# A hybrid S5 and RG-LRU layer on eight cores: the S5 set-up reordered, and gate units, GLU and decay moved between its stages

### What does this kernel compute?

```python
proj = rmsnorm(x, ln_g) @ w_in
u_a, z_a, u_b, z_b, g_a, g_b = split(proj)       # 512, 512, 1024, 1024, 1024, 1024 columns
# branch A: S5, 32 groups of 16 channels with 64 complex states each
y_a, s5_new = s5_mixer(u_a, ...)                 # Re(C h) + D u, h by a linear recurrence over tokens
y_a = gelu(y_a)
y_a = y_a * sigmoid(y_a @ w_glu + b_glu)         # the GLU
p_a = (y_a * silu(z_a)) @ w_pa
# branch B: causal convolution of width 4, then the RG-LRU
xc, conv_new = causal_conv(u_b, conv_buf, conv_w, conv_b)
r, i = sigmoid(xc @ wa + ba), sigmoid(xc @ wx + bx)     # block-diagonal
log_a = -8 * r * softplus(-lam)
g = sqrt(max(-expm1(2 * log_a), 0)) * (i * xc)
h[t] = exp(log_a)[t] * h[t-1] + g[t]
p_b = (h * silu(z_b)) @ w_pb
out = rmsnorm(x + (sigmoid(g_a) * p_a + sigmoid(g_b) * p_b) @ w_out, final_gain)
```

### What does the change do?

1. The transposed S5 input matrices `Gz` (and the mask `dmask`) move from the buffer that `z` writes to rows of `szb` (the gate of branch B) that are written only later, so `z` need not wait for `kv`. `bct` of the first half goes ahead of the last norm, and `kv` behind the first `z`.
2. The softplus of `lam` and the halved biases are computed among the first operations of VectorE. The weight loads 4 to 7 wait for all 17 norm blocks, not for 10.
3. `glu` is cut into two halves of two column blocks each; the third unit's halves are done inside `rec` 2 and 3.
4. 9 units of the SiLU gate of branch B come before the RG-LRU and 15 inside it (before: 16 and 8); in steps 4 to 7 the first of them (`zq`) goes on TensorE ahead of the others.
5. `decay` follows `exp` at once, ahead of `sqrt`, and all casts of the conv result are on VectorE (before: that of the middle unit of every chunk was on ScalarE).

```diff
+ZBS = 9
+ZCS = (2, 1, 1, 2, 2, 2, 3, 2)
...
     yield "norm", 7, 2
+    yield "bct", 0, 0
+    yield "bct", 1, 0
     yield "norm", 8, 2
-    for q in range(4):
-        yield "bct", q, 0
+    yield "z", 0, 0
+    yield "bct", 2, 0
+    yield "bct", 3, 0
     yield "kv", 0, 0
-    yield "z", 0, 0
...
+    yield "z", 1, 0
+    yield "ua", 0, 2
+    yield "ua", 1, 2
     for q in range(4):
         yield "toep", q, 0
+    yield "z", 0, 1
...
+    yield "y", 0, 0
+    yield "z", 1, 1
     yield "za", 0, 0
-    yield "z", 1, 0
...
+    yield "glu", 0, 0
+    yield "z", 0, 2
+    yield "y", 1, 1
+    yield "shout", 0, 1
+    yield "za", 3, 1
     for i in range(4):
         yield "za", i, 2
...
+    yield "glu", 1, 0
     yield "z", 1, 2
-    yield from zbs(5, 9)
     yield "y", 0, 2
-    yield from zbs(9, 12)
+    yield from zb_at("zb", 0, ZBS)
     yield "glu", 0, 1
     yield "ub", 0, 0
+    yield "ub", 0, 1
     yield "y", 1, 2
     yield "shout", 0, 2
-    yield from zbs(12, 14)
-    yield "ub", 0, 1
-    yield from zbs(14, 16)
     yield "gate", 0, 0
     yield "ub", 0, 2
-    yield "cast", 0, 1
     yield "gate", 0, 1
     yield "rec", 0, 0
+    yield "glu", 1, 1
+    n = ZBS
     for j in range(1, 9):
         if j < 8:
             yield "ub", j, 0
         yield "gate", j - 1, 2
         yield "exp", j - 1, 0
+        yield "decay", j - 1, 0
         if j < 8:
             yield "ub", j, 1
         yield "ga", j - 1, 0
         yield "sqrt", j - 1, 0
-        if j < 5:
-            for n in (14 + 2 * j, 15 + 2 * j):
-                yield "zc", n // 3, n % 3
-        if j == 1:
-            yield "glu", 0, 2
+        if j in (2, 3):
+            yield from zb_at("zc", n, n + ZCS[j - 1])
+            yield "ub", j, 2
+            yield "glu", j - 2, 2
+        elif j < 8:
+            yield from zb_at("zq", n, n + 1)
+            yield "ub", j, 2
+            yield from zb_at("zc", n, n + ZCS[j - 1])
+        else:
+            yield from zb_at("zc", n, n + ZCS[j - 1])
+        n += ZCS[j - 1]
         if j < 8:
-            yield "ub", j, 2
             yield "gate", j, 0
-            yield "cast", j, 1
         yield "ga", j - 1, 1
         if j < 8:
             yield "gate", j, 1
         yield "rec", j, 0
-        yield "decay", j - 1, 0
         yield "ga", j - 1, 2
...
+    Gz = [ybz_w[:, 2048 * r:2048 * r + 2048].rearrange("p (a b c) -> p a b c", a=16, b=8) for r in range(2)]
     A = Arena(ybz_w, 4224)
     junk = [A.take([128, D], BF16) for _ in range(2)]
     TA, TB = (A.take([128, 8, 8, 16]) for _ in range(2))
+    dmask = A.take([128, 512])
...
     A = Arena(R[:, T_off:T_end])
-    Gz = [A.take([128, 16, 8, 16]) for _ in range(2)]
     PWre, PWim = (A.take([128, 16, NK]) for _ in range(2))
     Bre, Bim = (A.take([128, 16, 16]) for _ in range(2))
-    dmask = A.take([128, 512])
...
                 if n3 == 0:
                     e.wait_ge(s_wab, 32)
-                if u == 1:
-                    e.wait_ge(s_xcm, k + 1)
-                else:
-                    e.wait_ge(s_xcb, 2 * k + 1 + u // 2)
+                e.wait_ge(s_xcb, n3 + 1)
...
             elif stage == "bct":
+                if k == 0:
+                    e.wait_ge(s_ch, 1)
                 e.wait_ge(s_s, side[stage, k, u, 0] + 1)
...
+        def glu(k, u):
+            yz = sza[:, :, NT * u:NT * u + NT]
+            if k == 0:
+                e.wait_ge(s_ya[u], 128)
+                e.wait_ge(s_za, 4 * u + 4)
+                e.tensor_tensor(out=yz.rearrange("p i (t c) -> p i t c", t=8), in0=ua[u].rearrange("p t i c -> p i t c"),
+                                in1=yz.rearrange("p i (t c) -> p i t c", t=8), op=ALU.mult).then_inc(s_gtm, 1)
+            e.wait_ge(s_gtm, u + 1)
+            for q in range(2):
+                e.wait_ge(s_gsg, 4 * u + 2 * k + q + 1)
+                o = two(yz[:, 2 * k + q, :])
+                e.scalar_tensor_tensor(out=o, in0=halves(ss(("glu", k, u, q))), scalar=1.0, in1=o, op0=ALU.add, op1=ALU.mult).then_inc(s_yg, 1)
...
                 tap(1, 2)
                 tap(2, 0)
+                cast(1)
+                if k in (2, 3):
+                    glu(k - 2, 2)
                 tap(2, 1)
...
-        e.wait_ge(s_xb, 10)
+        e.wait_ge(s_xb, NBLK)
         for n in range(4, RING):
             load(n)
```

More of the change, by code:

```diff
@@ L67, in put, with zb_at @@
             self.prior = (sem, 1)
+ZBS = 9
+ZCS = (2, 1, 1, 2, 2, 2, 3, 2)
+def zb_at(stage, a, b):
+    for n in range(a, b):
+        yield stage, n // 3, n % 3
 def plan():
@@ L88, in plan @@
     yield "norm", 7, 2
+    yield "bct", 0, 0
+    yield "bct", 1, 0
     yield "norm", 8, 2
-    for q in range(4):
-        yield "bct", q, 0
+    yield "z", 0, 0
+    yield "bct", 2, 0
+    yield "bct", 3, 0
     yield "kv", 0, 0
-    yield "z", 0, 0
-    for i in range(4):
-        yield "ua", i, 2
-    yield "shin", 0, 2
+    yield "z", 1, 0
+    yield "ua", 0, 2
+    yield "ua", 1, 2
     for q in range(4):
         yield "toep", q, 0
-    yield "za", 0, 0
-    yield "z", 1, 0
[L101 to L106, removed]
+    yield "z", 0, 1
+    yield "ua", 2, 2
+    yield "ua", 3, 2
+    yield "shin", 0, 2
+    yield "y", 0, 0
+    yield "z", 1, 1
+    yield "za", 0, 0
+    yield "za", 1, 0
     yield "y", 1, 0
     yield "shout", 0, 0
-    yield "z", 1, 1
+    yield "za", 2, 0
+    yield "za", 3, 0
+    yield "y", 0, 1
+    yield "za", 0, 1
+    yield "za", 1, 1
+    yield "za", 2, 1
+    yield "glu", 0, 0
[3 more added lines that the diff above has]
+    yield "za", 3, 1
     for i in range(4):
         yield "za", i, 2
[L112 to L118, removed]
+    yield "glu", 1, 0
     yield "z", 1, 2
-    yield from zbs(5, 9)
     yield "y", 0, 2
-    yield from zbs(9, 12)
+    yield from zb_at("zb", 0, ZBS)
     yield "glu", 0, 1
     yield "ub", 0, 0
+    yield "ub", 0, 1
     yield "y", 1, 2
     yield "shout", 0, 2
-    yield from zbs(12, 14)
-    yield "ub", 0, 1
-    yield from zbs(14, 16)
     yield "gate", 0, 0
     yield "ub", 0, 2
-    yield "cast", 0, 1
     yield "gate", 0, 1
     yield "rec", 0, 0
+    yield "glu", 1, 1
+    n = ZBS
     for j in range(1, 9):
@@ L166, in plan @@
         yield "out", b, 0
-def zbs(a, b):
-    for n in range(a, b):
-        yield "zb", n // 3, n % 3
 FRONT = ("norm", "ua", "za", "zb", "ub", "merge", "out")
@@ L187, in tables @@
         names = {"merge": ["gb", "pa", "pb"]}.get(stage, [stage])
-        if stage == "zc":
+        if stage in ("zq", "zc"):
             names = ["zb"]
@@ L192, in tables @@
                 ring.append((name, k))
-        parts = {"bct": 1, "kv": 1, "toep": 1, "z": 2, "y": 2, "glu": 4, "gate": 2, "ga": 1, "zc": 1, "merge": 2}.get(stage, 0)
+        if stage == "zq":
+            stage = "zc"
+        parts = {"bct": 1, "kv": 1, "toep": 1, "z": 2, "y": 2, "glu": 2, "gate": 2, "ga": 1, "zc": 1, "merge": 2}.get(stage, 0)
         for q in range(parts):
-            side[stage, k, u, q] = ns
-            ns += 1
+            if (stage, k, u, q) not in side:
+                side[stage, k, u, q] = ns
+                ns += 1
     return front, side, ring
@@ L387, in gated @@
         return ss(key).rearrange("p (b x) -> p b x", b=2)[:, :, 0:wide(u)]
+    s_fvl = sem("fvl")
     s_par, s_ln, s_small, s_mid = (sem(n) for n in ("par", "lnl", "smalls", "mid"))
@@ L410, in build_program @@
         sem(n) for n in ("zd", "z1", "v", "spf", "spd", "ge", "gsgd", "gtmd", "yg"))
-    s_ub, s_hp, s_cv, s_xcb, s_xcm, s_r, s_i, s_a2, s_a, s_q, s_g1, s_gg, s_gap, s_scan, s_yb, s_hst = (
-        sem(n) for n in ("ubd", "hp", "cv", "xcbd", "xcmd", "r", "i", "a2d", "a", "q", "g1", "ggd", "gapd", "scan", "ybd", "hstd"))
+    s_ub, s_hp, s_cv, s_xcb, s_r, s_i, s_a2, s_a, s_q, s_g1, s_gg, s_gap, s_scan, s_yb, s_hst = (
+        sem(n) for n in ("ubd", "hp", "cv", "xcbd", "r", "i", "a2d", "a", "q", "g1", "ggd", "gapd", "scan", "ybd", "hstd"))
     s_tgb, s_ma, s_mb, s_mT, s_wo, s_fg = (sem(n) for n in ("tgb", "mad", "mbd", "mTd", "wo", "fgd"))
@@ L431, in build_program @@
             fdone.append((s_zb, n + 1))
-        elif stage == "zc":
-            sdone.append((s_zb, n + 1))
+        elif stage in ("zq", "zc"):
+            if side["zc", k, u, 0] == len(sdone):
+                sdone.append((s_zb, n + 1))
         elif stage == "ub":
@@ L453, in build_program @@
         elif stage == "glu":
-            sdone += [(s_yg, 4 * u + q + 1) for q in range(4)]
+            sdone += [(s_yg, 4 * u + 2 * k + q + 1) for q in range(2)]
         elif stage == "gate":
@@ L546, in win @@
             return m
+        zahead = set()
         e.wait_ge(s_id, 16)
@@ L564, in pe @@
                 win(stage, k, u, bank_ab(key)).then_inc(s_f, 1)
-            elif stage in ("ga", "zc"):
-                win("zb" if stage == "zc" else stage, k, u, bank_cd((stage, k, u, 0))).then_inc(s_s, 1)
+            elif stage == "ga":
+                win(stage, k, u, bank_cd((stage, k, u, 0))).then_inc(s_s, 1)
```

(64 more changed lines are left out.)

### What did one profiled run look like?

How to read it: one execution, slowest core, us unless ns; L and a number is a source line. 1 busy time by engine, 2 the same in 40 slices (tenths; PEclk the granted TensorE clock), 3 DMA queues, 4 the chain that set the end, 5 groups by cost and what they waited for, 6 DMA issues and landing times.

```text
span 698.4 us, 10493 instructions; the slowest of 8 cores (693.0 to 698.4 us)
## 1 busy us (share of the span) xinstructions
PE 546.5 (78%) x3808; PEld 339.8 (49%) x3808; DVE 448.0 (64%) x592; ACT 333.3 (48%) x416; POOL 57.9 (8%) x94
## 2 busy tenths in 40 slices
PE   0386499996299887698886768767999999999882
PEld 0254395664166554365553434344666666644331
DVE  2898818999856421887797796695444444456554
ACT  3666824544045557398888577671111111134332
POOL 3010002000000000011021011012000300000000
PEclk9998759999599989899999989898999999999997
DMA  8858405544024310010221010106322752015732
GB/s 200 230 160 184 107 2 83 122 92 69 1 65 65 84 31 0 1 31 1 46 45 21 11 23 10 22 8 182 84 38 39 120 107 46 31 61 224 241 122 106
DMA packets 26466, 54.43 MB, mean 78 GB/s; under 512 B 3792, under 2 KB 11120, under 8 KB 26416
## 3 DMA queue, kind: packets, MB, share of 16 engines
q1 hardware_dynamic: 15648, 35.82, 16.5%
q0 software_dynamic: 10048, 17.35, 15.8%
q10 hardware_dynamic: 720, 0.60, 0.4%
HBM read 57.43 MB, written 13.14 MB: 101 GB/s over the span
## 4 chain that ended last, share of the span: by engine, by line
PE 48%; DVE 21%; ACT 13%; issue 13%; DMA 3%; DVEq 1%; ACTq 0%; SPq 0%
PE slot L544 21%; PE slot L684 9%; PE slot L576 7%; PE slot L675 4%; ACT ybz_w L861 2%; DVE R L1108 2%; ACT R L818 2%; DMA R<-x_all 2%; PE slot L647 2%; DVE R L1180 2%; PE slot L660 1%; DVE R L1146 1%; DVE R L1057 1%; DVE R L1058 1%; DMA small<-kvec_h 1%
## 5 line engine op out<-in xcount | busy, mean ns | idle before, releaser
L544 PE MATMUL slot<-hT,ring 128*128 128x352 bf16 x1536 | 250.9, 322 | 27.6 <-ACT R L818 18.5
L544 PEld LDWEIGHTS slot<-hT,ring 128*128 128x128 bf16 x1536 | 151.8, 100 | 118.8 <-issue 35.6
L1108 DVE SCALAR_TENSOR_TENSOR R<-slot,fvec,R 128x704 f32<-128x704 f32 (+1 forms) x72 | 67.6, 951 | 22.1 <-ACT halo L808 11.4
L576 PE MATMUL slot<-hT,ring 128*128 128x356 bf16 (+2 forms) x384 | 67.6, 334 | 16.3 <-DVE R L1108 16.3
L852 ACT ACTIVATE R<-slot 128x704 bf16<-128x704 f32 x24 | 18.2, 757 | 123.0 <-PE slot L544 115.9
L684 PE MATMUL slot<-ybz_w,ring 128*128 128x352 bf16 x384 | 63.3, 320 | 7.7 <-DVE ybz_w L1151 7.7
L694 PE MATMUL slot<-R 128*128 128x512 bf16 (+1 forms) x272 | 60.8, 379 | 8.1 <-DVE R L1180 5.0
L576 PEld LDWEIGHTS slot<-hT,ring 128*128 128x128 bf16 x384 | 39.7, 104 | 40.7 <-issue 18.7
L684 PEld LDWEIGHTS slot<-ybz_w,ring 128*128 128x128 bf16 x384 | 38.2, 100 | 28.9 <-issue 8.0
L1163 DVE SCALAR_TENSOR_TENSOR R<-R,slot 128x352 f32<-128x352 bf16 x48 | 22.9, 518 | 39.1 <-PE slot L675 38.7
L694 PEld LDWEIGHTS slot<-R 128*128 128x128 bf16 (+1 forms) x272 | 26.0, 98 | 42.3 <-issue 13.2
(11 more groups left out here) (171 smaller groups left out, 764.7 us busy)
## 6 DMA issues: line engine op xcount, KB each, us to landing
R<-x_all SPq DMA_DIRECT2D x25, 512.0 KB, 5.1
ring<-w_in_h POOLq DMA_DIRECT2D x40, 256.0 KB, 5.3
y_all<-R SPq DMA_DIRECT2D x9, 512.0 KB, 2.7
d_u<-R SPq DMA_DIRECT2D x3, 704.0 KB, 7.4
R<-d_u SPq DMA_DIRECT2D x24, 88.0 KB, 3.0
d_y<-R SPq DMA_DIRECT2D x3, 704.0 KB, 3.4
R<-d_y SPq DMA_DIRECT2D x24, 88.0 KB, 4.0
ring<-w_pb_h POOLq DMA_DIRECT2D x8, 256.0 KB, 3.9
```

Of the source, the lines that this page charges most:

```text
L544: m = e.matmul(out[:, 512 * h:512 * h + HB], lhsT=w[:, kk, :], rhs=hT[:, kk, t0:t0 + HB], start=kk == 0, stop=kk == 7)
L576: m = e.matmul(out[:, 512 * h:512 * h + cols], lhsT=w[:, kk, :], rhs=hT[:, kk, t0:t0 + cols], start=kk == 0, stop=kk == 7)
L1108: e.scalar_tensor_tensor(out=o, in0=tap_in(("ub", k, v), v, w), scalar=cw[w], in1=o, op0=ALU.mult, op1=ALU.add).then_inc(s_cv, 1)
```

### How fast was the old version?

| | us |
|---|---|
| median of 3 runs (700.14 to 701.43) | 700.57 |
| the profiled execution's own time | 699.92 |
| its span on the slowest core | 698.4 |
| TensorE busy (PE) | 546.5 |
| VectorE busy (DVE) | 448.0 |
| ScalarE busy (ACT) | 333.3 |
| GpSimd busy (POOL) | 57.9 |

### Faster or slower?

New time over old: 1.0036, so close to no change.

| | before | after |
|---|---|---|
| median, us | 700.86 | 703.67 |
| ratio of the times, with its 95% interval | | 1.0036 [1.0022, 1.0051] |
| span of the profiled execution, us | 698.4 | 700.8 |

A forecast was written before the change was run, and what follows sets the result against it. No engine was held to be full where the change acts; a chain between TensorE, ScalarE and VectorE was the limit. Terms -22 -12 -6 -9, with 4 back for new waits, gave -45: 655.5 us, range 638 to 682.

The forecast's parts named there:

- The S5 half steps start 22 us earlier: S5 start: first half step starts when the sine tables are ready, near 86 us, about 22 us earlier; the lead holds.
- the 5 feared: Norms: the early softplus may delay them by some 5 us; later weight loads give about as much back.
- Seven gate units leave the stretch behind the half steps, 12 us: Behind the half steps: seven gate units and the first recurrence step's 17 us of TensorE work, perhaps 12 us gained.
- The GLU of the third unit out of the first step, 6 us; 5 us in the later ones: Last GLU block, split and moved out of the first RG-LRU step: 6 us gained, 5 us charged in the RG-LRU.
- Steps of 24.3 us, since the early decay removes a wait of 30.1 us in all: RG-LRU: 24.3 us a step, moved units fit idle TensorE time, VectorE's 30.1 us wait for the decay's exponential ends.
- 9 to win down to the merge: RG-LRU steps up to the merge: 175 us in all, GLU included, instead of 184.2, 9 less.
- Casts on VectorE, 0.53 us a step: RG-LRU steps: VectorE's added casts cost 0.53 us a step, set against the gain.
- The strongest way to a slower time: All seven RG-LRU steps stretch to 30.2 us, 27 us more; only the start's 22 us arrive: 706 us; slower, chance 0.05.
- the 4 us set aside for new waits: Whole sum: 4 us given back for new waits.

### Why was the prediction wrong?

The forecast was 655.5 us, 45 less than before; the kernel took 703.67 us, a ratio of 1.0036 [1.0022, 1.0051]. The main cause of the slower time is the order of work inside an RG-LRU step, in two places. The decay early on ScalarE puts 2.16 us, and the exp table's load of 1.28 us, ahead of the eviction that VectorE's conv taps wait for. And one gate unit, or more, behind the step's last conv unit delays the SiLU that frees the PSUM slot of the next gate. With the decay alone put back the kernel took 696.64 us, with the units' order alone put back 697.54, with both 686.07: 17.6 us less than the changed kernel, and 2.1% faster than the kernel before. Either of the two taken away makes the kernel faster than before; only together they turn the gain of the other parts into a loss. Not all of what the RG-LRU lost is theirs: its six steps from the second `exp` to the last took 154.3 us before, 182.5 in the changed kernel and 164.1 with both put back, so 18.4 of the 28.1 us lost there are the two orders, and the other 9.7 remain with both put back, where the two steps that took over the third unit's GLU are 12.7 us longer than two without it. The early decay alone, put into the kernel before, made that 1.18% slower.

Point by point:

- *The S5 half steps start 22 us earlier.* Right in mechanism, a little too large: 18.0 us at the first scan (115.5 to 97.5 us) and 14.7 at the last (208.1 to 193.3). That the half steps follow each other at 15 us was misread: it holds for the first five of before (15.0 to 15.9 us apart), but the sixth came 31.1 us behind the fifth, and in the changed kernel the last two gaps are 24.5 and 23.5 us, with VectorE waiting up to 5.7 us for the GLU's block between the half steps. The first half step started not with the sine tables but at 91.69 us, right behind VectorE's last matrix preparation at 90.23. The softplus ahead of the first norm let that norm's first operation start at 23.2 us instead of 18.4, and the last at 74.4 instead of 71.0: so 3.4 us of the 5 feared were there. What the later weight loads give by themselves was not tried.
- *Seven gate units leave the stretch behind the half steps, 12 us.* Wrong: nothing was gained there. From the last half step's scan to the first `exp` it was 53.7 us before and 54.6 after. The premise was right, that TensorE is the limit there: seven units put back cost 16.9 us, 2.4 each. The mistake was where the seven came from. In TensorE's order 11 units stood behind the last half step before and 9 after; the other five were taken from ahead of it, where TensorE had waited up to 12.7 us at once for VectorE. And of the 11, more than two had already run when the scan of the last half step started at 208.1 us, so that about as many were left as now. The nine ran as one block of 24.0 us, 2.67 each at a granted clock of 0.90; before, four ran in 9.77 us, 2.44 each, at 1.00. An average over 44.4 us of busy TensorE hid which units stood on which side.
- *The GLU of the third unit out of the first step, 6 us; 5 us in the later ones.* The first step became 11.9 us shorter (40.7 to 28.8), more than forecast, and 17.1 (to 23.7) with both orders put back. In the steps that took the GLU over it costs 12.7 us (31.5 and 30.4 against 24.6 us, in the kernel with both orders put back). It was moved, not saved. The 5 us counted VectorE's work alone; the GLU also holds the side slots, and with both orders put back TensorE waited 7.3 us in all, in four waits, until VectorE had read them.
- *Steps of 24.3 us, since the early decay removes a wait of 30.1 us in all.* This is the step of the forecast that failed most. The wait went, as forecast. But in the six steps from the second `exp` to the last the conv taps waited 41.4 us for ScalarE's eviction, and those steps took 182.5 us instead of 154.3: 28.1 us lost, where the forecast had 9 to win down to the merge. The wait that vanished had not set the length of the step: taken away by the early decay alone, in the kernel before, the steps with two gate units grew from 24.6 to between 27.2 and 28.3 us. It stood late in the step, where the decay and its table load filled ScalarE's idle time. Moved forward in ScalarE's order, the decay charges its 2.16 us to all that stands behind it there.
- *Casts on VectorE, 0.53 us a step.* Harmless: with one in three back on ScalarE the time was the same (696.51 against 696.64 us, both with the decay put back).
- *The strongest way to a slower time: more users of the two side slots stretch all steps to 30.2 us, 706 us.* Near in effect, with steps of 28.4 to 33.7 us, and in the slots half right: TensorE waited up to 4.0 us for a slot behind the SiLU. But the number of users did not do it. With the same 15 units in the steps, in another order and the decay late, the steps with two of them and no GLU were 24.3 to 24.6 us. It was given 1 chance in 20, from busy shares that could not tell an order.

Even with both orders put back the kernel is at 686.07 us, not at 655.5: 30.6 us more. Up to the first `exp` it is 12.5 us ahead of the kernel before, where the forecast had 34 (22 and 12): 21.5 short. The first step gives 17.1 where 6 were forecast. From the second `exp` to the merge 9 were to be won and 15.5 are lost: 9.7 in the six steps, where the two with the GLU cost 12.7 us and the one with three gate units took 28.7 us, and 5.8 behind the last `exp` (28.5 us against 22.8 before). That is 34.9 us in all, and the 4 us set aside for new waits come off it. The stretch behind the last `exp` is where the early decay is of use: it took 23.0 us with the decay early and the same gate units in it, and VectorE's scan started 11.3 us behind `exp` instead of 17.4, where it had to wait 6.40 us for the decay. From these rows I estimate that the decay late in all steps but the last would give some 5.5 us more, about 680 us; it was not tried.

The table load itself bears on this. The Trainium skill, page "ScalarE: Activation LUTs", section "What ACT_TABLE_LOAD costs", gives about 1283 ns for it and a drain of about 1380 ns more at each switch of sets. This trace agrees with the first (1.28 us at every load) and not with the second: `exp` starts at 371.75 us behind a load that started at 370.45, 1.30 us later, and the load started at once behind the tanh before it. The trace decides: a switch in this chain costs 1.3 us. A step with gate units has three loads before and after; what changed is that one of them came onto the chain.

### What carries over to other kernels?

A wait that a move removes is worth only what the next path leaves. Before moving an operation in an in-order queue, list what stands behind it in its new place and which of that is waited for. Busy shares of a stage say that work would fit, not that it fits in a given order: compare the step's milestones (here `exp` to eviction, and `exp` to the next gate) instead. And work taken out of a stage counts only on the side of its last dependency where its engine is the limit.

### What did the runs show of the hardware?

TensorE's granted clock fell in the steps with the long gaps. In the steps of 24.6 us it was 1.00; it was 1.00 also in the steps of 27 us with two gate units and no GLU that either order put back alone gave; in the changed kernel's six steps, where both orders add up, it was 0.85 to 0.94. After a wait of 3.88 us for a slot, 16 matmuls took 3.63 us, at a mean granted clock of 0.69 between the levels of 1.2 and 2.4 GHz, instead of 2.55 at 1.00, so that a wait was paid for a second time in slower matmuls. In the kernel before, the steps without gate units were not the short ones: they took 27.4, 27.4 and 25.8 us at 0.94, 0.88 and 0.87, those with two units 24.6 at 1.00. That the clock alone makes this difference is not shown. Over the whole kernel the same 3808 matmuls are busy for 551.6 us in the changed kernel and for 541.5 in the one with both orders put back:

```profile
PE 541.5 (79%) x3808; PEld 335.6 (49%) x3808; DVE 450.3 (66%) x600; ACT 329.3 (48%) x409; POOL 58.1 (8%) x94
```
